# Modulation products in four column groups of the PE, their partial sums added by the product that turns the rows

## What was changed

The eight products of a slab are dealt to four groups of 32 columns: product c writes the PSUM rows 32g to 32g+31, with g = c mod 4, and its weights are 32 columns wide instead of twice the number of slabs. So each group holds a partial sum over two of the eight products of every slab. The copy takes all 128 rows. The four transposes become products with a matrix `fold` of 128 x 32, in which row 32g+r has a one in column r: they turn the rows and add the four partial sums at once. `fold` is made by a reduction over the identity matrix when the window is placed. The names of semaphores change as well.

```diff
-WINDOW = 2 * (2 * SLABS - 1)
+GROUPS = 4
+LANES = P // GROUPS
+CENTRE = 2 * (SLABS - 1)
+WINDOW = CENTRE + LANES
...
+        self.fold = es.enter_context(nc.sbuf_tensor(f"fold{l}{first}", [P, LANES], F32))
...
     def place(self, dve):
-        self.nc.vector.memset(self.window[:], 0.0).then_inc(self.placed, 1)
-        dve.wait_ge(self.placed, 1)
-        self.nc.vector.tensor_copy(self.window[:, :, WINDOW // 2 - 1:WINDOW // 2 + 1], self.m["cond"][:]).then_inc(self.placed, 1)
+        v, ident = self.nc.vector, self.m["mats"][:, IDENT, :]
+        v.tensor_reduce(self.fold[:], ident.rearrange("p (g r) -> p r g", g=GROUPS), AX.X, ALU.add).then_inc(self.placed, 1)
+        v.memset(self.window[:], 0.0).then_inc(self.placed, 1)
+        dve.wait_ge(self.placed, 2)
+        v.tensor_copy(self.window[:, :, CENTRE:CENTRE + 2], self.m["cond"][:]).then_inc(self.placed, 1)
...
             for c in range(NC):
-                mm = self.nc.tensor.matmul(self.sums[0:2 * self.count, :], self.window[:, c, w0:w0 + 2 * self.count],
-                                           self.slab[:, n % 2, c, :], start=n == 0 and c == 0, stop=n == self.count - 1 and c == NC - 1)
+                g = c % GROUPS
+                mm = self.nc.tensor.matmul(self.sums[g * LANES:(g + 1) * LANES, :], self.window[:, c, w0:w0 + LANES],
+                                           self.slab[:, n % 2, c, :], start=n == 0 and c < GROUPS,
+                                           stop=n == self.count - 1 and c >= NC - GROUPS)
...
-        self.nc.scalar.copy(self.rows[0:2 * self.count, :], self.sums[0:2 * self.count, :]).then_inc(self.rows_ready, 1)
+        self.nc.scalar.copy(self.rows[:], self.sums[:]).then_inc(self.rows_ready, 1)
...
-            mm = self.nc.tensor.transpose(self.mod_ps[:, b, :], self.rows[0:k, b * P:(b + 1) * P], self.m["mats"][0:k, IDENT, 0:k])
+            mm = self.nc.tensor.matmul(self.mod_ps[:, b, :], self.rows[:, b * P:(b + 1) * P], self.fold[:, 0:k], start=True, stop=True)
```

More of the change, by code:

```diff
@@ L150, in __init__ @@
         self.nc, self.m, self.d, self.l, self.first, self.count = nc, m, d, l, first, count
-        self.full, self.used = ([sm(f"slab_{x}{j}") for j in range(2)] for x in ("full", "used"))
-        self.rows_ready, self.turned, self.steps = sm("rows_ready"), sm("mod_turned"), sm("mod_steps")
+        self.full, self.used = ([sm(f"slab{l}{first}_{x}{j}") for j in range(2)] for x in ("full", "used"))
+        self.rows_ready, self.turned, self.steps = sm(f"rows_ready{l}{first}"), sm(f"mod_turned{l}{first}"), sm(f"mod_steps{l}{first}")
         self.slab = es.enter_context(nc.sbuf_tensor(f"slab{l}{first}", [P, 2, NC, SLAB], F32))
-        self.placed = sm("window_placed")
+        self.placed = sm(f"window_placed{l}{first}")
         self.window = es.enter_context(nc.sbuf_tensor(f"window{l}{first}", [P, NC, WINDOW], F32))
+        self.fold = es.enter_context(nc.sbuf_tensor(f"fold{l}{first}", [P, LANES], F32))
         self.rows = es.enter_context(nc.sbuf_tensor(f"modrows{l}{first}", [P, SLAB], F32))
@@ L166, in place @@
     def place(self, dve):
-        self.nc.vector.memset(self.window[:], 0.0).then_inc(self.placed, 1)
-        dve.wait_ge(self.placed, 1)
-        self.nc.vector.tensor_copy(self.window[:, :, WINDOW // 2 - 1:WINDOW // 2 + 1], self.m["cond"][:]).then_inc(self.placed, 1)
+        v, ident = self.nc.vector, self.m["mats"][:, IDENT, :]
[3 more added lines that the diff above has]
+        v.tensor_copy(self.window[:, :, CENTRE:CENTRE + 2], self.m["cond"][:]).then_inc(self.placed, 1)
     def products(self, pe, slabs=None):
-        pe.wait_ge(self.placed, 2)
+        pe.wait_ge(self.placed, 3)
         for n in slabs or range(self.count):
```

## What the kernel has to compute

```python
def trunk(x, cond, s0, prm):
    for l in range(DEPTH):
        mod = (jax.nn.silu(cond) @ prm['ada_w'][l] + prm['ada_b'][l])[:, None, :]   # (2 vectors) x 1024 @ 1024 x 6144
        sh1, sc1, g1, sh2, sc2, g2 = jnp.split(mod, 6, axis=-1)
        h = rmsnorm(x, prm['norm1_g'][l]) * (1 + sc1) + sh1
        ...                                # layer 0: delta mixer and convolution, layer 1: Fourier mix -> mix
        x = x + g1 * mix
        h = rmsnorm(x, prm['norm2_g'][l]) * (1 + sc2) + sh2
        x = x + g2 * peer(h, ...)          # product-key experts: most of the time
```

## Where the time went without the edit

| | |
|---|---|
| time, median of 3 runs | 4202.06 us (4194.35 to 4204.77) |
| the profiled execution: own time, span | 4213.64 us, 4211.9 us |
| busy share of the span: PE, weight loads, DVE, ACT, POOL | 92%, 82%, 72%, 38%, 38% |
| mean granted clock of the PE | 0.963 |
| modulation products on the PE | 384 instructions, two for each product |
| slabs | 24 transfers of 2048 KB |

### One profiled run, no edit

One profiled execution on the slowest core, in us unless ns is written; L12 is line 12 of the kernel. 1 busy time (PEld: TensorE's weight loads), 2 busy tenths in 40 slices (PEclk: granted clock), 3 DMA queues, 4 the chain that ended last, 5 costly groups with the idle time before them and its releaser, 6 DMA issues. The chain is left out here.

```text
span 4211.9 us, 57757 instructions
## 1 busy us (share of the span) xinstructions
PE 3893.3 (92%) x21495; PEld 3447.1 (82%) x21495; DVE 3044.8 (72%) x5609; ACT 1611.6 (38%) x2924; POOL 1618.7 (38%) x1132
## 2 busy tenths in 40 slices
PE   6998888899999999989999978799999999899996
PEld 1898887678788888879999757787888888799996
DVE  3566875267887878758888723678878787588887
ACT  1331001222465666523333331234656565233332
POOL 1000110031344444458777200304444444577772
PEclk9999998999999999989999999899999999899998
DMA  5210001232799999989999712227999999899995
GB/s 208 82 41 21 1 1 61 100 110 96 276 303 325 309 336 319 327 307 371 380 376 379 270 76 80 76 103 283 313 321 318 335 314 325 309 375 379 376 379 195
DMA packets 586322, 1006.09 MB, mean 239 GB/s; under 512 B 307776, under 2 KB 374592, under 8 KB 581696
## 3 DMA queue, kind: packets, MB, share of 16 engines
q1 hardware_dynamic: 430400, 532.50, 38.6%
q0 software_dynamic: 118784, 402.85, 26.3%
q10 hardware_dynamic: 36864, 67.13, 4.4%
HBM read 876.48 MB, written 125.83 MB: 238 GB/s over the span
## 5 line engine op out<-in xcount | busy, mean ns | idle before, releaser
L747 PE MATMUL p0ups<-hi,p0uwhi 128*128 128x512 f32 x1024 | 408.6, 399 | 2.9 <-DVE p0uwlo L868 2.9
L747 PE MATMUL p1ups<-hi,p1uwhi 128*128 128x512 f32 x1024 | 408.6, 399 | 2.2 <-DVE p1uwlo L868 2.2
L747 PE MATMUL p1ups<-lo,p1uwhi 128*128 128x512 f32 x1024 | 400.1, 391 | 0.0
L747 PE MATMUL p0ups<-lo,p0uwhi 128*128 128x512 f32 x1024 | 400.0, 391 | 0.0
L747 PE MATMUL p1ups<-hi,p1uwlo 128*128 128x512 f32 x1024 | 399.5, 390 | 0.0
L747 PE MATMUL p0ups<-hi,p0uwlo 128*128 128x512 f32 x1024 | 399.3, 390 | 0.0
L1178 PE MATMUL p0vps<-p0vwhi,p0vvhi 128*128 128x384 f32 x1024 | 344.7, 337 | 24.0 <-DVE p0vwlo L1149 23.9
L1178 PE MATMUL p1vps<-p1vwhi,p1vvhi 128*128 128x384 f32 x1024 | 344.8, 337 | 21.9 <-DVE p1vwlo L1149 21.8
L1178 PE MATMUL p1vps<-p1vwlo,p1vvhi 128*128 128x384 f32 x1024 | 343.9, 336 | 0.0
L1178 PE MATMUL p0vps<-p0vwlo,p0vvhi 128*128 128x384 f32 x1024 | 343.8, 336 | 0.0
L1178 PE MATMUL p0vps<-p0vwhi,p0vvlo 128*128 128x384 f32 x1024 | 343.8, 336 | 0.0
(11 more groups left out here) (486 smaller groups left out, 10927.5 us busy)
## 6 DMA issues: line engine op xcount, KB each, us to landing
p0uraw<-in_u SPq DMA_DIRECT2D x128, 512.0 KB, 6.5
p0vraw<-in_vrows SPq DMA_DIRECT2D x128, 512.0 KB, 6.6
p1uraw<-in_u SPq DMA_DIRECT2D x128, 512.0 KB, 5.9
p1vraw<-in_vrows SPq DMA_DIRECT2D x128, 512.0 KB, 6.2
slab<-in_ada_w SPq DMA_DIRECT2D x24, 2048.0 KB, 8.2
a_scratch<-p0ua_out ACTq DMA_DIRECT2D x128, 256.0 KB
a_scratch<-p1ua_out ACTq DMA_DIRECT2D x128, 256.0 KB
g_scratch<-p0ug SPq DMA_DIRECT2D x64, 384.0 KB, 10.2
```

Source lines behind the costliest of these rows:

```text
L747: mm = nc.tensor.matmul(psums[b % 2][:], x[:, b % 3, c * P:(c + 1) * P], y[:, c, S_CTX:T], start=c == 0 and n == 0, stop=c == NC - 1 and n ...
```

## Forecast, written ahead of the run

Where the change acts, alternating slab transfers and PE work were taken to set the pace. Stage savings of 13, 15, 12 and 0.5 us, with 3 us taken back, were summed as minus 38 us: 4164 us, range 4150 to 4200.

## Measured

The edit saved 0.66% of the run time.

The changed kernel takes 4175.04 us (median of 5 runs, 4174.4 to 4178.99) against 4204.77 us (4194.35 to 4213.71): a ratio of 0.9934, 95% interval 0.9917 to 0.9951. That is 29.7 us by the medians, 28 by the ratio and 21 to 35 by its interval. The forecast was 4164 us in a range of 4150 to 4200.

A forecast was written before the change was run, and what follows sets the result against it.

The forecast's parts named there:

- main step: On the PE, for a slab's products: four products in separate column groups run side by side, while the transfers stay.
- A slab falls from 7.04 to about 2 us: PE time per slab: a quarter of 7.04 us, or twice that at the lower clock.
- First modulation stage: Second pair of slabs issued about 6 us earlier, its products ending near 49.5 instead of 62.7: minus 13 us.
- Norm with six slabs: Norm before the Fourier mix: slabs end near 2430, the norm's own chain sets the end at about 2435.5: minus 15 us.
- Mixer's output: Mixer output stage: shorter products mid-chain, last load 5 us sooner and its products 5 us shorter: together minus 12 us.
- The other three norms: Remaining norms with modulation work: the norm's own chain ends about as late as the modulation, so only minus 0.5 us.
- 3 us taken back: Allowance against the gain: the PE idles longer and starts the next stage at the lower clock, costing 3 us.

## Afterwards

### Why the prediction was right, and where its terms were off

The forecast was right in its main step: products in different column groups of the PE run at the same time, and that is the main cause of the gain. With all products in one group, 32 columns wide as in the change, a slab took 7.0 us at the higher clock and the kernel 4210.7 us; with two groups 3.5 us and 4184.3 us; with four 1.9 us and 4175.0 us. So the width of a product did not make the gain, and neither did the earlier transfers: a third slab buffer in the kernel before, which took every wait for a transfer out of the products of two stages, brought 5 us.

The forecast was 38 us less; the medians differ by 29.7 us (21 to 35 by the interval). Point by point, against two profiles: that of before, and that of a control, the kernel before with only its semaphores renamed (4201.66 us). Stage lengths run from a stage's first transfer or instruction to that of the next.

- *A slab falls from 7.04 to about 2 us, or twice that at the lower clock.* It does: 1.92 us at the higher clock and 3.64 us at the lower. (The forecast calls the 32 instructions of 14.12 us products; they are two for each of sixteen products, so two slabs, and its 7.04 us a slab stands.) The Trainium skill ("TensorEngine Tiling (Array Packing)", Theoretical Speedup) gives up to 4x for a small dimension of at most 32; 7.04 to 1.92 us is 3.7x, and the trace agrees.
- *First modulation stage, minus 13 us, the products ending at 49.5 us.* It lost 9.7 to 11.5 us (41.5 and 43.3 to 31.8). The products ended at 50.6 and not at 49.5 us: both slabs of the second pair were worked at the lower clock, 3.64 us each. The turning product took 0.65 us more.
- *Norm with six slabs, minus 15 us, the norm's own chain then sets the end.* It lost 14.2 to 14.5 us (59.9 and 60.2 to 45.7), but the norm's own chain does not set the end: the last two slabs ran at the lower clock, and their products end at 2409.1 us, together with the norm's last instruction, where the forecast had them 5.5 us ahead of it. The copy and the turning product then still follow, so the bias starts 1.8 us later. The size came out because the two ends are so close. (The last scaling, put at 2432.2 us by the forecast, ended at 2432.7.)
- *Mixer's output, minus 12 us.* It lost 10.5 to 14.3 us (72.6 and 76.4 to 62.1). Most of the spread is the PE's clock: 40 equal instructions took 4.68 us in the control (granted clock 0.96) and 7.62 us in the profile of before (0.57). That the 12 lies in between is partly luck. The forecast added 3 us for shorter products amid the stage, 5 us for an earlier last load and 5 us for the products on it, which makes 13 and not 12. The last load went out 9 to 12 us sooner, not 5 (8 with the first part); its products shrank by 3.4 us and not 5 since they met the lower clock, and the turning product took 1.5 us more.
- *The other three norms, minus 0.5 us.* This is the term that had even its sign wrong: they grew by 2.5 us (127 to 129.5). Nothing was allowed for the turning product. Four transposes took 0.41 us (0.59 in the norm before the last experts); four fp32 products with 128 rows are eight instructions, 1.06 us at the higher clock and 1.87 us at the lower, and they stand at the end of every stage, with only the bias behind them. In these norms the PE now idles 12.5 to 24.1 us before them (12.57 in the norm before the first experts), and they ran at the lower clock, 1.87 us in each. That is 4.2 us more in the three together; part of it is offset because the copy of the rows, which waited 0.7 and 0.3 us for the slabs' products in two of them, waits for them no more.
- *3 us taken back for a PE that starts the next stage at the lower clock.* The traces don't show it apart: from the first slab's transfer on, everything outside the six stages took 3881.9 us after and 3869.5 to 3885.3 us in the other profiles.

The forecast's terms for the stages add up to 40.5 us before the 3 us are taken back. Against the control the six stages lost 32.2 us, and its span of 4202.8 us became 4173.1 us, 29.7 us less, as the medians say. The pair of profiles by itself would have said 38.8 us and so seemed to bear out the forecast to the microsecond; that is chance, since the profiled execution of before (4213.64 us) lay 9 us above the median of 4204.77 us.

Another comparison gives the same picture: from one group of 32 columns to four groups the time falls by 36 us, close to the forecast (two series of runs, in which the kernel before took 4202.0 and 4204.8 us), while everything that the change brings with it besides (fold, window, the product in place of the transpose) costs 8.7 us by the medians (0.09 to 0.29% by the interval). Five turning products that are 0.64 us longer and one that is 1.3 us longer make 4.5 us of that (1.05 and 1.86 us with one group, 0.41 and 0.59 before). Where the others lie is open: with one group of 32 columns the six stages are only 2.8 us longer than in the control, and what is left is within the scatter of the untouched stages.

Why a saving of 104 us of PE time gave 30 us: the slabs' products alone set the end in three of the six stages only. There what remains is the transfer (7.9 to 13.9 us from issue to landing, 8.8 in the median, before a buffer's next products). In the other three norms the norm's own chain was already about as long.

### What to carry to other kernels

Products with few weight columns that add up over the contraction can be dealt to the PE's column groups and their partial sums added later: look for it where the view of a stage shows narrow products (here 8 or 12 columns at 7.0 us a slab, as long as with 128) on the chain that ends the stage. Price the operation that adds the partial sums at the clock that it will meet: what makes the PE faster also makes it idle, and here a step of 0.41 us at the end of a stage became one of 1.06 us with eight instructions in place of four, and of 1.87 us at the lower clock. Before terms are judged from one pair of profiles, take a second profile of the unchanged program; here it moved the six stages by 5 us.

### What the runs showed of the hardware

The order of the products inside a slab does not matter. With the two products of each group following each other, as the kernel names them, a slab took 1.95 us, as with the groups in turn (1.92). In both orders eight weight loads go out within 0.2 us at the start of the slab, and then four every 0.43 us. A queue that stands still while its head waits for its group would have taken 4.3 us for a slab (an estimate from 0.43 us a pass). The Trainium skill ("TensorE: Matmul & The Clock Gate", Part 3, What overlaps and what doesn't) says that matmuls start and end strictly in program order; by that rule the four products in a row, two groups' worth, could not have filled all four groups from the start, and the measurement decides against it for column groups, as far as the order that the kernel names is that of the PE's queue, which the trace does not show.

The overlap is nearly complete for fp32: four weight loads every 0.43 us at the higher clock, against one before, each in front of a pass of 512 columns, with the four groups writing different rows of one PSUM tile. A slab as a whole shrank 3.7 times.
